# Spreading the chunks set aside, reordering the last scatter, and moving the position tables' loads in a two-block transformer kernel

**Trace summary.** The page is one execution under the profiler, slowest core; times in us unless marked ns, Lnnn a source line. Parts: engine busy times, 40 slices in busy tenths (PEclk is TensorE's granted clock), DMA queues, the critical chain, the costliest instruction groups (busy, mean ns, idle before and its releaser), DMA issues.

```text
span 2896.6 us, 30995 instructions
## 1 busy us (share of the span) xinstructions
PE 2621.7 (91%) x13335; PEld 1551.9 (54%) x13335; DVE 810.1 (28%) x1764; ACT 484.7 (17%) x1030; POOL 56.0 (2%) x85
## 2 busy tenths in 40 slices
PE   8999999999999999999999898887999998766665
PEld 5678878578883445444444342333556885232322
DVE  2525511435512553332122121111344422010101
ACT  1620010230012022222021101113111212000001
POOL 1000000000003000000000000000200000000000
PEclk9999999999999999999999999998999999777777
DMA  8654443464456211121528999999722377999995
GB/s 280 216 161 145 174 160 138 164 221 145 161 171 161 81 58 58 44 73 58 203 91 332 421 421 421 421 421 388 166 87 77 113 274 314 421 421 421 421 421 240
DMA packets 201019, 663.81 MB, mean 229 GB/s; under 512 B 13426, under 2 KB 58784, under 8 KB 151732
## 3 DMA queue, kind: packets, MB, share of 16 engines
q1 hardware_dynamic: 192912, 641.97, 57.8%
q0 software_dynamic: 7776, 19.81, 3.1%
q10 hardware_dynamic: 196, 0.06, 0.0%
HBM read 660.67 MB, written 9.57 MB: 231 GB/s over the span
## 4 chain that ended last, share of the span: by engine, by line
PE 72%; DMA 22%; ACT 3%; DVE 2%; issue 1%; ACTq 0%; DVEq 0%
PE ps L505 41%; DMA ring<-in_w_e 22%; PE ps L526 8%; PE ps L1119 7%; PE ps L686 5%; PE ps L621 1%; PE ps L1073 1%; PE ps L1099 1%; PE ps L934 1%; PE ps L956 1%; PE ps L889 1%; PE ps L902 1%; DMA ring<-in_w_ada 1%; PE ps L877 1%; PE ps L552 1%
## 5 line engine op out<-in xcount | busy, mean ns | idle before, releaser
L505 PE MATMUL ps<-normed,ring 128*128 128x256 f32 (+1 forms) x3456 | 948.4, 435 | 13.2 <-ACT normed L2001 9.0
L505 PEld LDWEIGHTS ps<-normed,ring 128*128 128x128 f32 x3456 | 659.0, 192 | 280.6 <-issue 208.1
L1119 PE MATMUL ps<-ring,arena 128*32 128x256 f32 (+1 forms) x4384 | 597.8, 529 | 191.1 <-DMA ring<-in_w_e 183.3
L1119 PEld LDWEIGHTS ps<-ring,arena 128*32 128x32 f32 (+1 forms) x4384 | 194.5, 133 | 575.4 <-DMA ring<-in_w_e 286.4
L505 PE MATMUL ps<-arena,ring 128*128 128x256 f32 (+1 forms) x832 | 254.0, 462 | 1.3 <-DVE small L1247 1.3
L526 PE MATMUL ps<-ring,normed 128*128 128x512 f32 x512 | 222.8, 593 | 0.0
L505 PEld LDWEIGHTS ps<-arena,ring 128*128 128x128 f32 x832 | 156.1, 190 | 88.1 <-issue 73.1
L1328 DVE COPY arena<-ps 128x256 f32<-128x256 f32 (+1 forms) x102 | 56.0, 554 | 419.0 <-PE ps L505 175.1
L526 PEld LDWEIGHTS ps<-ring,normed 128*128 128x128 f32 x512 | 96.2, 190 | 116.2 <-issue 116.1
L686 PE MATMUL ps<-arena,ring 128*128 128x256 f32 x704 | 152.3, 379 | 0.0
L686 PEld LDWEIGHTS ps<-arena,ring 128*128 128x128 f32 x704 | 133.8, 190 | 18.2
(11 more groups left out here) (263 smaller groups left out, 1826.9 us busy)
## 6 DMA issues: line engine op xcount, KB each, us to landing
ring<-in_w_e SPq DMA_DIRECT2D x366, 1024.0 KB, 17.8
ring<-in_w_in SPq DMA_DIRECT2D x56, 1024.0 KB, 7.4
ring<-in_w_ada SPq DMA_DIRECT2D x48, 1024.0 KB, 7.3
ring<-in_ffn_w_up SPq DMA_DIRECT2D x88, 512.0 KB, 5.9
ring<-in_ffn_w_down SPq DMA_DIRECT2D x22, 1024.0 KB, 5.0
ring<-in_dil_w_qkv SPq DMA_DIRECT2D x18, 1024.0 KB, 5.1
arena<-in_w_e SPq DMA_DIRECT2D x14, 1024.0 KB, 13.3
ring<-in_sb_w_qkv SPq DMA_DIRECT2D x12, 1024.0 KB, 13.5
```

The lines of the kernel that those rows point to most:

```text
L505: ins = mm(o[:, 0:n], slots[k // 4][:, k % 4, f * P:(f + 1) * P], src[:, k, 0:n], start=k == 0, stop=k == kts - 1)
L1119: ins = mm(o[w * g:w * g + w, 0:cols], lhs(2 * c + j), slot[:, j, g * cols:(g + 1) * cols], start=c == 0 and j == 0, stop=c == KT // 2 - 1 ...
```

**Timings so far.**

- median of 3 runs: 2900.28 us (2899.67 to 2901.08)
- profiled execution: 2898.4 us, span 2896.6 us
- TensorE busy: 2621.7 us (91%)
- VectorE, ScalarE, GpSimd busy: 810.1, 484.7, 56.0 us
- chain that ended last: PE 72%, DMA 22%, ACT 3%, DVE 2%
- mean DMA rate: 229 GB/s
- largest loads: 366 chunks of w_e into the ring, 14 + 4 set aside

**Reference program.**

```python
for i in range(DEPTH):                                  # DEPTH = 2
    mod = silu(c) @ w_ada[i] + b_ada[i]                 # shifts, scales, gates (6 x 1024)
    modc = silu(c_ctx) @ w_ada[i] + b_ada[i]            # the same for the context tokens
    h = modulate(rmsnorm(x, g_norm1[i]), sh1, sc1)
    ... = split(h @ w_in[i])
    ya = neighbourhood_attn(qa, ka, va, kac, vac, na_rpb[i])   # table of relative positions
    yb = differential attention; yc = gated spatial MLP
    x = x + gt1 * branch_merge(ya, yb, yc, gates, w_branch[i], w_out[i])
    h2 = modulate(rmsnorm(x, g_norm2[i]), sh2, sc2)
    x = x + gt2 * ec_moe(h2, w_router[i], w_e1[i], w_e3[i], w_e2[i])
    # layer 0 does both steps for the 256 context tokens xc too
return rmsnorm(x, g_final)

def ec_moe(h, w_r, w1, w3, w2):     # 16 experts, each takes its top 32 tokens
    gate, idx = top_k(swapaxes(softmax(h @ w_r), 1, 2), cap)
    hid = silu(xin @ w1) * (xin @ w3)
    ye = (hid @ w2) * gate
    return scatter-add of ye
```

**Modification.** The eight chunks set aside in layer 0 are no longer those at places 8 to 15 of the expert stream but at 8, 13, 18, 22, 27, 31, 36 and 40; layer 1 keeps 8 to 17. After the experts of layer 0 the scatter comes before the modulation panels: two panels follow layer 1's first sum of squares, two follow its first projection, and their chunks stand in the stream accordingly. The tables of positions of both layers are skewed in DRAM early, in two buffers, and a layer's tiles are loaded once its second projection has been copied out.

```diff
+ASIDE_AT = ((8, 27, 22, 40, 18, 36, 13, 31), (8, 9, 10, 11, 12, 13, 14, 15, 16, 17))
...
         for c0 in (6, 7, 0, 1, 4, 2, 3, 5):
             panel(w, c0 * BRANCH)
+            if i and c0 == 6:
+                ada_panels(ADA_LAYER // 2)
...
-        held = [len(out) + NSLOT + j for j in range(ASIDE_FIRST[i] + ASIDE_THEN)]
+        held = [len(out) + at for at in ASIDE_AT[i]]
...
         if i == 0:
-            ada_panels(ADA_LAYER)
+            ada_panels(ADA_LAYER // 2)
... TensorE, start of a layer
                 if last:
                     ada_part()
                     ada_part()
+                    ada_fold()
+                    ada_fold()
                 gemm_T(1, H, qtok, fresh=True)
+                if last:
+                    ada_part()
+                    ada_part()
+                gemm_N(1, H, qtiles)
                 if last:
                     ada_fold()
                     ada_fold()
-                gemm_N(1, H, qtiles)
... TensorE, end of the experts
-                if not last:
-                    ada_part()
-                    ada_part()
                 scatter(3)
-                if not last:
-                    ada_fold()
-                    ada_fold()
... VectorE
                 modulated_norm(i, 0, 2)
+                if last:
+                    ada_columns(ADA_LAYER // 2)
...
                 for g in range(4):
                     evac(UT[:, g, 0:qtok], qtok)
+                for t in range(qtiles):
+                    evac(VG[:, t, :], 512)
+                stamp().then_inc(tile_turn.sem, tile_turn.up())
                 if last:
                     ada_columns(ADA_LAYER // 2)
-                for t in range(qtiles):
-                    evac(VG[:, t, :], 512)
...
-                if not last:
-                    ada_columns(ADA_LAYER // 2)
... ScalarE
                 norm(X, 2 * S)
+                if last:
+                    ada_copies(ADA_LAYER // 2)
                 scale_shift(i, 0, 2)
...
-                if not last:
-                    ada_copies(ADA_LAYER // 2)
... GpSimd
+            for i in range(DEPTH):
+                gp.dma_start(rpb_scratch[:, :, 48:48 + 2 * NA_WIN_C - 1], a["na_rpb_2"][i]).then_inc(loads["rpb_out"], 16)
+                gp.wait_ge(loads["rpb_out"], 16 * (i + 2))
+                for h in range(NA_HEADS):
+                    gp.dma_start(dram(rpb_shear[i], ...), dram(rpb_scratch, ...)).then_inc(loads["rpb_shear"], 16)
+                gp.wait_ge(loads["rpb_shear"], 16 * NA_HEADS * (i + 1))
             for i in range(DEPTH):
                 gp.wait_ge(dma_free.sem, dma_free.nth("gp"))
                 ... (small loads of the layer)
-                (the same copy and skewing, here, once the arena is free)
+                gp.wait_ge(tile_turn.sem, tile_turn.nth("gp"))
                 (loads of the position tiles)
```

More of the change, by code:

```diff
@@ L317, in build @@
         bias_shear = nc.dram_tensor("dil_bias_shear", [3 * DIL_HEADS, P * 386], F32, kind="Internal").ap()
-        rpb_shear = nc.dram_tensor("na_bias_shear", [NA_HEADS, NA_DR + 1, GRID_W * 130], F32, kind="Internal").ap()
+        rpb_shear = [nc.dram_tensor(f"na_bias_shear{i}", [NA_HEADS, NA_DR + 1, GRID_W * 130], F32, kind="Internal").ap()
+                     for i in range(DEPTH)]
         def sem(name):
@@ L345, in build @@
         dma_free = sig("arena_free_for_loads")
+        tile_turn = sig("position_tiles_may_load")
         rope_ready = sig("rope_ready")
@@ L2301, in _ @@
             for i in range(DEPTH):
+                gp.dma_start(rpb_scratch[:, :, 48:48 + 2 * NA_WIN_C - 1], a["na_rpb_2"][i]).then_inc(loads["rpb_out"], 16)
+                gp.wait_ge(loads["rpb_out"], 16 * (i + 2))
+                for h in range(NA_HEADS):
+                    gp.dma_start(dram(rpb_shear[i], h * (NA_DR + 1) * GRID_W * 130, [[GRID_W * 130, NA_DR + 1], [129, GRID_W], [1, P]]),
+                                 dram(rpb_scratch, (h * 15 + 4) * P, [[P, NA_DR + 1], [0, GRID_W], [1, P]])
+                                 ).then_inc(loads["rpb_shear"], 16)
+                gp.wait_ge(loads["rpb_shear"], 16 * NA_HEADS * (i + 1))
+            for i in range(DEPTH):
                 gp.wait_ge(dma_free.sem, dma_free.nth("gp"))
@@ L2320, in _ @@
                         gp.dma_start(BN[hh * GRID_W:(hh + 1) * GRID_W, h, :, :],
-                                     dram(rpb_shear, (h * (NA_DR + 1) + 1 - hh) * GRID_W * 130 + GRID_W - 1,
+                                     dram(rpb_shear[i], (h * (NA_DR + 1) + 1 - hh) * GRID_W * 130 + GRID_W - 1,
                                           [[P, GRID_W], [GRID_W * 130, NA_DR], [1, GRID_W]])).then_inc(loads["rpb_in"], 16)
```

**Forecast.** The prediction took the weight stream to bound the two expert stages and TensorE the work between. From 2900.3 us it took 4 for the spread chunks, 6 for the scatter and nothing for the tables: 2890.3 us, range 2884 to 2896.

**After the run.** The edit hardly moved the run time (-0.36%).

| | before | after |
|---|---|---|
| median | 2899.98 us (2896.01 to 2901.62, 6 runs) | 2889.82 us (2884.82 to 2890.33, 6 runs) |
| ratio | | 0.9964, 95% interval 0.9954 to 0.9974 |
| span of the profiled execution | 2896.6 us | 2888.3 us |
| TensorE busy | 2621.7 us | 2623.4 us |

The account below looks back on a forecast made before the run.

Parts of the forecast that it names:

- the spread chunks: Layer 0's expert stage: spreading the eight held chunks keeps the weight stream going; gain 7.6 - 3.5 = about 4 us.
- the scatter put first: End of layer 0's experts: scattering before the panels moves the chain 9.9 us forward, less 3.7 us; gain about 6 us.
- both terms: The chunk forecast for layer 0's expert stage: 7.6 us of stopped loads regained, less 3.5 us coming back.
- The 7.6 us of stopped loads: Layer 0's expert stage: chunks 8 to 15 free no slot, so loads stop in two 6 us stretches, about 7.6 us lost.
- 3.5 us off for a gather: Second gather: 2.8 chunks outstanding (7 us) against 9.3 us without consumption, plus perhaps 1 us from smaller spacing afterwards.
- The counting of slots: Layer 0's expert stream: with the eight spread, a slot comes free about every 2.16 us and the stream keeps going.
- 9.9 us less wait: Last scatter of layer 0: it starts behind two modulation panels; scattering first moves this chain 9.9 us forward.
- 3.6 us of panels moved into bound work: Behind layer 1's first projection: two panels move into TensorE-bound work, costing 2 x 1.85 = 3.7 us.
- Position tables: nothing: Early skewing only takes traffic from a TensorE-bound place; the late load still precedes the first neighbourhood scores; nothing counted.
- The way to the other side: Start of layer 1: late ScalarE panel copies and position tiles delay it about 12 us, for 2902 us; slower 0.03.

**Why the prediction was right in its total and not in its terms.**

The forecast was 2890.3 us, and the kernel took 2889.8 us against 2900.0. It was put together as 4 us from the spread chunks, 6 us from the scatter put first and nothing from the tables. The mechanisms of the first two were seen rightly, but the runs put some 8 us on the spread and about 2 us on scatter and tables together, and "nothing" for the tables was wrong in kind. The errors cancelled: that the total came out within 0.5 us is luck.

- **The main cause is the spread of the eight chunks set aside.** Alone it took the kernel from 2898.9 to 2890.3 us, a ratio of 0.9972 (0.9962 to 0.9983), 8 us; taken out of the changed kernel it left 2897.6 us, a ratio of 0.9990. Chunks that come from outside the ring free no slot; eight in a row nearly stopped the loads (DMA share 0.66 and 0.08 in two stretches of 6 us), in a stage that waits for loads later on. Spread, the share is 1.0 there, and the stage, from the first expert product of layer 0 to the last copy of an expert's output, goes from 459.9 to 454.3 us. With the stretch behind it, up to the end of layer 1's first two projections, the spread alone gained 7.5 us.
- **The spread was sized at 4 us, too small, and both terms have a part in it.** The 7.6 us of stopped loads were read from those two stretches; the next 16 us ran at 385 and 366 GB/s in place of 421. From 15 to 88 us into the stage the loads lost 9.4 us against the full rate before and 2.6 us after, by the bytes that landed. I took 3.5 us off for a gather that would find all free slots filled; the trace has that hole, at 1.8 us by the DMA share (0.82 over 10 us). The counting of slots was right in kind: with the chunks at every second place the loads ran dry during the products (share 0.60 over 8 us), 7.9 us were lost, and the stage gained 0.9 us.
- **A shift that is no gain:** with the chunks spread alone the stretch behind the stage fell from 64.2 to 62.3 us. The granted clock fell earlier, so the last product of the stage took 8.5 in place of 7.1 us, and the two panels behind it, which wait for their loads, 1.9 and 2.9 in place of 3.6 us each. It stands the same in the trace with the chunks at every second place, where the loads were hardly ahead. But it leaves less to the scatter: with the chunks spread, the wait that it takes away is 7.6 us and no longer 9.9.
- **The scatter put first was sized at 6 us by TensorE alone.** Of the change as a whole, 9.9 us less wait and 3.6 us of panels moved into bound work were both as said; 1.4 us went because layer 1's first projection ended later behind the last addition into x (32.1 against 30.7 us; it did so in the trace with the tables alone too, 32.2 us, so it is not shown to be the order's cost). Missed was that the second projection's weights now stand behind four panel chunks. Alone, the new order made the kernel slower: 2904.0 us, a ratio of 1.0018 (1.0009 to 1.0026), with a wait of 5.6 us for those weights. Together with the tables and on top of the spread it adds little: 0.9964 against 0.9972, some 2 us, which the intervals do not part from zero; the two stretches in the trace are 3.3 us shorter.
- **"Position tables: nothing" held only for the part alone** (2898.9 us, ratio 1.0001). With the scatter first they decide: the changed kernel with the tables back in their old place took 2896.9 us, a ratio of 0.9993, 7 us of the gain lost, and the stretch behind the experts grew from 59.2 to 67.6 us. While GpSimd's skewing copies were in flight the DMA engines were busy (share 1.04) but moved 182 GB/s in place of 382. By the Trainium skill, "DMA: Bandwidth & Descriptors", sections "Queues, rings and completion order" and "Issuing engines are not separate DMA queues", all issuing engines share the same 16 DMA engines, which take turns between the queues' packets. The trace agrees that the queues share them: the ring's loads take longer to land (17.0 us median in that stretch against 11.1 us).
- **The way to the other side** was told as late panel copies on ScalarE and late position tiles, 12 us. ScalarE's copies were done by 2007.57 us, when the first vectors to scale had just come, and the tiles were all issued by 2057.4 us, 61 us ahead of the first neighbourhood scores at 2118.3 us. The risk that the runs showed was the DMA queue.

Not settled: how the 10 us of the medians divide to the microsecond. The stretches sum to 10.9 us, the profiled spans differ by 8.3 us, and the 2.6 us between them lie outside the two stretches, in work that has not changed (2.1 us of them ahead of the stage). Nor is it measured what the scatter gives on top of the other two: the spread with the tables moved and the scatter left in its place was not run.

**What to carry to other kernels.**

With a ring that is filled as it is used, chunks held outside it should be mixed into the stream so that slots still come free at least as fast as a chunk loads (here one held in four or five: a slot every 2.2 us, a load every 2.49 us), and the count must run through the consumer's pauses. When work is moved earlier to take a wait away, ask what its weights will now queue behind, and what other queue's small copies run in that stretch. Parts of a change that do nothing alone, or harm, can be conditions of each other: take them out one at a time from the whole as well as putting them in one at a time.

**What was not expected of the hardware.**

Copies of 224 KB from DRAM to DRAM that skew small rows went with half the total rate (182 GB/s against 382) while the DMA share stood at 1.04 and 1.03; the weights' own queue moved 1.03 MB in those 10 us, 103 GB/s. So the share tells that the engines are taken, not that they deliver. The same copies between 150 and 250 us, where TensorE was bound by its own work, raised the share from 0.60 to 0.89 and from 0.42 to 0.80 and made nothing later that the trace shows: a later group of products on TensorE starts between 343.1 and 344.2 us in all eight traces, with and without them.
